# Vector-engine work of the up stage moved into PSUM banks, and the compressed branch set on every second step

**Profile.** The page is one execution under the profiler, slowest core; times in us unless marked ns, Lnnn a source line. Parts: engine busy times, 40 slices in busy tenths (PEclk is TensorE's granted clock), DMA queues, the critical chain, the costliest instruction groups (busy, mean ns, idle before and its releaser), DMA issues. The chain is left out here.

```text
span 1522.3 us, 19578 instructions
## 1 busy us (share of the span) xinstructions
PE 1417.6 (93%) x7318; PEld 1111.6 (73%) x7318; DVE 839.1 (55%) x1411; ACT 403.2 (26%) x891; POOL 660.0 (43%) x523
## 2 busy tenths in 40 slices
PE   5989979999999999998899789899999897999997
PEld 5779756778888888886787768666566686876675
DVE  4995557843433689999681353343455314136632
ACT  2000235533111211122110221134455302135420
POOL 4670513234665667778396336410000053642220
PEclk9996989999999999999899889999999998999998
DMA  5420200012243345555562312100000021310111
GB/s 197 145 91 14 70 28 29 29 56 70 97 163 112 97 139 192 193 193 170 184 203 83 118 43 90 61 29 14 15 0 1 28 84 57 97 59 29 43 42 56
DMA packets 37377, 130.24 MB, mean 86 GB/s; under 512 B 4400, under 2 KB 4656, under 8 KB 37040
## 3 DMA queue, kind: packets, MB, share of 16 engines
q1 hardware_dynamic: 27072, 94.16, 18.9%
q10 hardware_dynamic: 10224, 34.94, 6.5%
HBM read 126.98 MB, written 2.10 MB: 85 GB/s over the span
## 5 line engine op out<-in xcount | busy, mean ns | idle before, releaser
L934 POOL TENSOR_TENSOR wlo<-raw,whi 128x1024 fp32r<-128x1024 f32 x171 | 421.4, 2464 | 14.3
L930 POOL TENSOR_TENSOR whi<-raw,ones 128x2 fp32r<-128x2 f32 x171 | 52.9, 309 | 807.3 <-DMA raw<-in_w 807.2
L427 PE MATMUL bank<-ysplit,whi 128*128 128x512 f32 x960 | 298.1, 392 | 3.7 <-DVE ysplit L1905 3.7
L427 PE MATMUL bank<-hhi,whi 128*128 128x512 f32 x648 | 271.7, 419 | 9.6 <-DVE hlo L1428 5.8
L427 PE MATMUL bank<-hhi,wlo 128*128 128x512 f32 x648 | 258.3, 399 | 0.0
L427 PE MATMUL bank<-hlo,whi 128*128 128x512 f32 x648 | 258.3, 399 | 0.0
L427 PEld LDWEIGHTS bank<-ysplit,whi 128*128 128x128 f32 x960 | 179.7, 189 | 40.4 <-issue 4.1
L931 POOL TENSOR_SCALAR whi<-raw 128x1022 fp32r<-128x1022 f32 x171 | 191.5, 1120 | 0.0
L427 PE MATMUL bank<-ysplit,wlo 128*128 128x512 f32 x480 | 187.4, 390 | 0.0
L427 PEld LDWEIGHTS bank<-hhi,whi 128*128 128x128 f32 x648 | 125.1, 193 | 47.7 <-issue 13.0
L427 PEld LDWEIGHTS bank<-hhi,wlo 128*128 128x128 f32 x648 | 125.0, 193 | 27.6
(11 more groups left out here) (251 smaller groups left out, 2018.1 us busy)
## 6 DMA issues: line engine op xcount, KB each, us to landing
raw<-in_w SPq DMA_DIRECT2D x171, 512.0 KB, 3.5
arena<-in_ada ACTq DMA_DIRECT2D x48, 512.0 KB, 4.3
xbuf<-in_xT SPq DMA_DIRECT2D x8, 256.0 KB, 4.3
first<-in_w ACTq DMA_DIRECT2D x1, 2048.0 KB, 7.7
xbuf<-in_w ACTq DMA_DIRECT2D x1, 2048.0 KB, 8.0
xbuf<-in_xT ACTq DMA_DIRECT2D x8, 256.0 KB, 4.7
out_t<-xbuf SPq DMA_DIRECT2D x8, 256.0 KB, 2.2
first<-in_uq ACTq DMA_DIRECT2D x1, 768.0 KB, 7.1
```

Of the source, the lines that this page charges most:

```text
L427: m = mm(b[:, :], w[:, s, k * P:(k + 1) * P], x, start=(k == 0 and part == 0), stop=(k == DC - 1 and part == 2))
L930: g.tensor_tensor(whi[:, s, 0:2], raw[:, s, 0:2], ones[:, :], ALU.mult)
L934: g.tensor_tensor(wlo[:, s, :], raw[:, s, :], whi[:, s, :].bitcast(F32), ALU.subtract)\
```

**Timings so far.**

| | before |
|---|---|
| median of three runs | 1524.25 us |
| the profiled execution, its time and span | 1524.71 us, 1522.3 us |
| TensorE busy | 1417.6 us, 93% |
| VectorE busy | 839.1 us, 55% |
| ScalarE busy | 403.2 us, 26% |
| GpSimd busy | 660.0 us, 43% |
| mean granted clock of TensorE | 0.96 |

**Task.**

```python
def first_block(x, ...):                      # 512 tokens x 1024
    h = rms_norm(x, norm1_g)
    (q, k_c, v_c, k_s, v_s, k_w, v_w, g_nsa, u_conv, g_merge) = split(h @ w_in)
    # compressed branch: blocks of 32 tokens every 16, 31 of them, through a small MLP
    kc, vc = gelu(blk(k_c) @ ck1) @ ck2, gelu(blk(v_c) @ cv1) @ cv2
    o = g0 * softmax(q kc) vc + g1 * attn(q, k_s, v_s) + g2 * attn(q, k_w, v_w)
    z = causal_dwconv(a * sigmoid(gate), dw_w) + dw_b       # 512 channels, 31 taps
    ...
    x = x + (g_a * y_attn + g_b * y_conv) @ w_out
    return x + conv_ffn(rms_norm(x, norm2_g), ...)

def conv_ffn(h, w_up, dw_w, dw_b, w_down):
    u = causal_dwconv(h @ w_up, dw_w) + dw_b                # 5632 channels, 3 taps
    a, v = split(u, 2)
    return (silu(a) * v) @ w_down                           # 2816 -> 1024

c_act = silu(c)
mod = c_act @ ada_w[layer] + ada_b[layer]                   # 1024 -> 3072, layers 0 and 1
```

**Change tried.**

- The first taps of the long convolution that run ahead of the blocks of the compressed branch are 24 rather than 32 (`TAPS_FIRST`); the other eight go to the end of the list, which is worked off in the attention's steps.
- Scores, transposes and values of the compressed branch stand at steps 1, 3, 5, 7 / 5, 7, 9, 11 / 13, 15, 16, 17, with three buffers `cp`; its addition to the output and the split of the output stand at later steps.
- The up units rotate through six banks (`UP`). Banks 4 and 5 hold `cact`, the modulation's vector.
- The tanh goes into the bank of the pair's first unit, and the product is formed there; `ft` is gone.
- The modulation starts at unit 4 rather than 12, and each row block is two products of 128x512 with one operand in PSUM; the second half's sums go to `modp`. The eight row blocks left for the down stage come one per unit.
- The split of the first eight `fa` into high and low parts stands at every second unit from 20 to 34 rather than at the last eight.
- The first 18 down units take the banks in the order 2, 3, 6, 7, 4, 5, 1, 0, after a wait for the last row block in the up stage.

```diff
+CMP_S, CMP_TURN, CMP_O, N_HIGH = (1, 3, 5, 7), (5, 7, 9, 11), (13, 15, 16, 17), (18, 20, 28, 36)
-ADA_AT = 12
+ADA_AT = 4
+ADA_UP = 2 * FC - ADA_AT
+def fa_first(i):
+    return (i - 20) // 2 if 20 <= i < 36 and i % 2 == 0 else None
 def ada_late(i):
-    j = 2 * FC - ADA_AT + 2 * (i - DC)
-    return range(min(j, 6 * DC), min(j + 2, 6 * DC))
+    j = ADA_UP + i - DC
+    return range(j, j + 1) if j < 6 * DC else ()
+UP, CACT = (0, 1, 2, 3, 6, 7), (4, 5)
...
             for i in range(2 * FC):
                 part = unit("up", i, src=y_parts, first=(lambda k: dve_did.at(("n2lo", k))) if i == 0 else None,
-                            inline=False)
+                            inline=False, pool=UP)
...
+            pe.wait_ge(*dve_did.at(("ada", ADA_UP - 1)))
             for i in range(FC):
...
-                for n in range(DC if i < LATE else 0):
+                for n in (2, 3, 6, 7, 4, 5, 1, 0) if i < LATE else ():
...
             def ffn_tanh(j):
                 act.wait_ge(*dve_did.at(("ut", 2 * j)))
-                if j >= 2:
-                    act.wait_ge(*dve_did.at(("fs", j - 2)))
-                A(ft[:, j % 2, :], ua[:, (2 * j) % 4, :], ACT.Tanh, scale=0.5).then_inc(*act_did.up(("ft", j)))
+                A(bank.of(("up", 2 * j))[:, :], ua[:, (2 * j) % 4, :], ACT.Tanh, scale=0.5)\
+                    .then_inc(*act_did.up(("ft", j)))
...
-            TAPS_FIRST = 8
-            steps = [(k, c) for c in range(CC) for k in range(TAPS - 1, TAPS - 1 - TAPS_FIRST, -1)]
-            steps += [(k, c) for k in range(TAPS - 1 - TAPS_FIRST, -1, -1) for c in range(CC)]
+            TAPS_FIRST = (8, 8, 7, 1)
+            steps = [(k, c) for c in range(CC) for k in range(TAPS - 1, TAPS - 1 - TAPS_FIRST[c], -1)]
+            steps += [(k, c) for k in range(TAPS - 2, -1, -1) for c in range(CC) if k < TAPS - TAPS_FIRST[c]]
...
-                if 2 <= i < 2 + TT:
-                    cmp_max(i - 2)
+                if i in CMP_S:
+                    cmp_max(CMP_S.index(i))
...
-                if 3 <= i < 3 + TT:
-                    cmp_norm(i - 3)
+                if i - 2 in CMP_S:
+                    cmp_norm(CMP_S.index(i - 2))
...
             def ada_unit(j):
                 dve.wait_ge(*adaload[j % 2].at(j))
-                V.tensor_tensor_reduce(ada[:, j % 2, :], ada[:, j % 2, :], cact, 1.0, 0.0, ALU.mult, ALU.add,
-                                       modc[:, j // (3 * DC), j % (3 * DC):j % (3 * DC) + 1])\
-                    .then_inc(*dve_did.up(("ada", j)))
+                if j >= ADA_UP:
+                    V.tensor_tensor_reduce(ada[:, j % 2, :], ada[:, j % 2, :], cact, 1.0, 0.0, ALU.mult, ALU.add,
+                                           modc[:, j // (3 * DC), j % (3 * DC):j % (3 * DC) + 1])\
+                        .then_inc(*dve_did.up(("ada", j)))
+                    return
+                for half, acc in enumerate((modc, modp)):
+                    at = slice(half * 512, half * 512 + 512)
+                    V.tensor_tensor_reduce(ada[:, j % 2, at], bank.tiles[CACT[half]][:, :], ada[:, j % 2, at], 1.0, 0.0,
+                                           ALU.mult, ALU.add, acc[:, j // (3 * DC), j % (3 * DC):j % (3 * DC) + 1])\
+                        .then_inc(*dve_did.up(("ada", j) if half else ("ada0", j)))
...
-                bank.freed(("up", i), dve_did, ("ut", i))
+                if i % 2:
+                    bank.freed(("up", i), dve_did, ("ut", i))
             def ffn_mul(j):
                 dve.wait_ge(*act_did.at(("ft", j)))
-                sa, sv = (2 * j) % 4, (2 * j + 1) % 4
-                link(V.scalar_tensor_tensor(ft[:, j % 2, :], ft[:, j % 2, :], 1.0, ua[:, sa, :], ALU.add, ALU.mult))
-                V.tensor_tensor(fa[:, j, :], ft[:, j % 2, :], ua[:, sv, :], ALU.mult)\
-                    .then_inc(*dve_did.up(("fs", j)))
+                b, sa, sv = bank.of(("up", 2 * j)), (2 * j) % 4, (2 * j + 1) % 4
+                link(V.scalar_tensor_tensor(b[:, :], b[:, :], 1.0, ua[:, sa, :], ALU.add, ALU.mult))
+                V.tensor_tensor(fa[:, j, :], b[:, :], ua[:, sv, :], ALU.mult).then_inc(*dve_did.up(("fs", j)))
+                bank.freed(("up", 2 * j), dve_did, ("fs", j))
```

More of the change, by code:

```diff
@@ L247, in program @@
         nspread = area(T)
-        cp = area(512).rearrange("p (s n) -> p s n", s=2)
+        cp = area(768).rearrange("p (s n) -> p s n", s=3)
         ytmp = arena[:, tail:tail + T]
@@ L277, in program @@
         ua = chunks(area(4 * T), 4)
-        ft = chunks(area(2 * T), 2)
         ada = area(2 * D).rearrange("p (s n) -> p s n", s=2)
@@ L282, in program @@
         sqt = sb("sqt", [2, T])
-        modc = sb("modc", [2, 3 * DC])
+        modc, modp = sb("modc", [2, 3 * DC]), sb("modp", [2, 3 * DC])
         statf = stat[:].rearrange("p a b -> p (a b)")
@@ L543, in cmp_turn @@
                 for j in range(2):
-                    m = nc.tensor.transpose(b[:, j * P:(j + 1) * P], cp[:, qt % 2, j * P:(j + 1) * P], ident[:, :])
+                    m = nc.tensor.transpose(b[:, j * P:(j + 1) * P], cp[:, qt % 3, j * P:(j + 1) * P], ident[:, :])
                 m.then_inc(*pt_done.up(("cmp", qt)))
@@ L599, in _ @@
                     n_turn(i - 2)
-                if 4 <= i < 4 + TT:
-                    cmp_turn(i - 4)
-                if 2 <= i < 2 + TT:
-                    cmp_scores(i - 2)
+                if i in CMP_TURN:
+                    cmp_turn(CMP_TURN.index(i))
+                if i in CMP_S:
+                    cmp_scores(CMP_S.index(i))
                 if i % TT == 0:
@@ L611, in _ @@
                     n_spread((i - 6) // TT)
-                if 9 <= i < 13:
-                    cmp_values(i - 9)
+                if i in CMP_O:
+                    cmp_values(CMP_O.index(i))
             for i in range(1, DC):
@@ L1088, in cmp_exp @@
                 act.wait_ge(*sm_ready.at(("cmp", qt)))
-                A(cp[:, qt % 2, 0:256], cp[:, qt % 2, 0:256], ACT.Exp).then_inc(*p_ready.up(("cmp", qt)))
+                A(cp[:, qt % 3, 0:256], cp[:, qt % 3, 0:256], ACT.Exp).then_inc(*p_ready.up(("cmp", qt)))
             def cmp_copy(qt):
@@ L1118, in _ @@
                     n_copy(i - 2)
[L1119 to L1122, removed]
+                if i in CMP_TURN:
+                    cmp_copy(CMP_TURN.index(i))
+                if i in CMP_S:
+                    cmp_exp(CMP_S.index(i))
                 if i % TT == TT - 1 and i < n:
@@ L1126, in _ @@
                     n_spread_copy((i - 6) // TT)
[L1127 to L1130, removed]
+                if i in CMP_O:
+                    cmp_out(CMP_O.index(i))
+                if i in N_HIGH:
+                    o_high(N_HIGH.index(i))
             def gb_evac(i):
@@ L1205, in _ @@
                     ffn_tanh(i // 2 - 1)
-                if i >= 2 * FC - DC:
-                    fa_high(i - (2 * FC - DC))
+                if fa_first(i) is not None:
+                    fa_high(fa_first(i))
             ffn_tanh(FC - 1)
-            ada_load(2 * FC - ADA_AT + 1)
+            ada_load(ADA_UP + 1)
             for i in range(DC, FC):
@@ L1501, in _ @@
                 dve.wait_ge(*dve_did.at(("z", c)))
-                taps(TAPS_FIRST)
+                taps(TAPS_FIRST[c])
             blocks(0)
@@ L1556, in _ @@
             bank.freed("cmp2", dve_did, "cmp2")
+            taps(3)
+            q_low(2)
             taps(2)
-            q_low(2)
-            taps(3)
             q_low(3)
@@ L1594, in n_out, with n_add_cmp @@
                     link(V.tensor_tensor(nacc(i), nacc(i), hs[:, 0, :], ALU.add))
-                    dve.wait_ge(*act_did.at(("cmp", "o", i)))
-                    V.tensor_tensor(nacc(i), nacc(i), ncmp(i), ALU.add).then_inc(*dve_did.up(("N", "o", i)))
+            def n_add_cmp(i):
+                dve.wait_ge(*act_did.at(("cmp", "o", i)))
+                V.tensor_tensor(nacc(i), nacc(i), ncmp(i), ALU.add).then_inc(*dve_did.up(("N", "o", i)))
             def o_low(i):
@@ L1604, in cmp_max @@
                 x = 128 + qt * 8
-                S, c3 = bank.of(("S", "cmp", qt)), cp[:, qt % 2, :].rearrange("p (h n) -> p h n", h=HEADS)
+                S, c3 = bank.of(("S", "cmp", qt)), cp[:, qt % 3, :].rearrange("p (h n) -> p h n", h=HEADS)
                 dve.wait_ge(*s_done.at(("cmp", qt)))
-                if qt >= 2:
-                    dve.wait_ge(*pt_done.at(("cmp", qt - 2)))
+                if qt >= 3:
+                    dve.wait_ge(*pt_done.at(("cmp", qt - 3)))
                 link(V.tensor_tensor(c3, S[:, 0:256].rearrange("p (h n) -> p h n", h=HEADS),
@@ L1619, in cmp_norm @@
                 x = 128 + qt * 8
-                c3 = cp[:, qt % 2, :].rearrange("p (h n) -> p h n", h=HEADS)
+                c3 = cp[:, qt % 3, :].rearrange("p (h n) -> p h n", h=HEADS)
                 r = rinv[:, x:x + 8]
@@ L1670, in _ @@
                     n_max(i)
-                if 2 <= i < 2 + TT:
-                    cmp_max(i - 2)
+                if i in CMP_S:
```

(31 more changed lines are left out.)

**Forecast.** The prediction took TensorE to bound nearly the whole kernel, with gains only where it waits or runs at the lower clock. Gains of 10 to 11, 4.0 plus 2, and 7 us made about 23 us, giving 1501 us, range 1488 to 1514.

**Outcome.** Faster: a run takes 1.4% less time than it did.

The changed kernel takes 1501.53 us (median of six runs, 1496.68 to 1509.73) against 1524.15 us before: 22.6 us less, a ratio of 0.9856 with a 95% interval of 0.983 to 0.9882. The profiled execution took 1507.28 us, 5.7 us above the median; that of before took 1524.71 us, close to its median.

A forecast was written before the change was run, and what follows sets the result against it.

The forecast's parts named there:

- The turn from up to down: Between up and down stages: waits and low clock fall from 17 us to 6, saving 10 to 11 us.
- That VectorE keeps up: Up stage: with products and modulation vector in banks, a unit pair costs VectorE 9 to 10 us against TensorE's 11.
- The clock behind the first wait: Compressed branch's blocks: the 4.0 us wait goes, the 0.61 clock behind it mostly stays; 2 us for a later fall.
- The attention's steps: Compressed branch's steps, 190 to 228 us: twice the distance should help against latency, though eight taps come back; 7 us gained.
- this risk: Attention's steps: added taps make VectorE the limit and TensorE's clock falls; with a costly down-stage wait, 1530 us.

The follow-up runs named there:

- The up stage alone: The kernel before with only the up stage's part of the change, taps and attention's steps as before: 1512.72 us, ratio 0.9914.
- the taps alone: The kernel before with only the taps' order changed, 24 instead of 32 ahead of the compressed branch's blocks, eight in the attention's steps: 1512.49 us, ratio 0.9919.
- the taps ahead of the steps: The changed kernel with the eight deferred taps done ahead of q, where VectorE stands idle, instead of in the attention's steps: 1499.23 us, ratio to before 0.9825.
- new places alone: The kernel before with only the compressed branch's work moved to later attention steps, with three buffers; taps and up stage as before: 1525.27 us, ratio 0.9997.

**Why the total held while two of its three terms missed.**

The kernel gained 22.6 us, from 1524.15 to 1501.53 us. The prediction had 1501 us, but as the sum of other terms; that the total agrees is luck.

**The main cause.** About 20 us come from the 128 matmuls with which the compressed branch starts, and from the wait ahead of them. Before, VectorE did eight more taps of the long convolution first, its blocks came late, TensorE waited 4.0 us, its clock fell to 1.2 GHz (a granted clock of 0.50 in 120 to 134 us) and stayed there through all 128: 27.5 us. Now the blocks are ready, TensorE doesn't wait, and the same matmuls run at 2.4 GHz (a granted clock of 1.00 there) in 14.4 us. The first step of the attention starts at 157.5 instead of 177.4 us. With only the taps' order changed it started at 158.1 us, and the kernel took 1512.5 us, as the taps cost 7.5 us in the steps. With a wait of 4.5 us put back into the changed kernel, and nothing else, the matmuls took 27.5 us again and the kernel 1521.3 us, not distinguishable from the kernel before as measured beside it (ratio 0.9986, 0.9957 to 1.0014).

**The turn from up to down: the reason was right, the size a little too large.** The prediction put 10 to 11 us there: a wait of 11.7 us and 5 us of low clock would become a new wait of 3.7 us for the last row block of the modulation and 2.5 us of low clock. The turn fell from 21.2 to 12.0 us, 9.2 us. TensorE's waits at the turn, before:

```profile
722.59 0.77 PE L663 MATMUL bank<-hhi,whi 128*128 128x512 f32 x1 [7.54 <-DVE arena L1761]
...
728.32 0.79 PE L663 MATMUL bank<-hhi,whi 128*128 128x512 f32 x1 [4.11 <-DVE arena L1761]
```

After:

```profile
707.46 0.79 PE L670 MATMUL bank<-hhi,whi 128*128 128x512 f32 x1 [3.33 <-DVE modp L1755]
```

The waits gave 8.3 us (11.65 to 3.33) of the forecast 8. The low clock gave 0.9 us and not 2.5, since it had cost less before than counted: without the waits the turn took 9.5 us before and takes 8.7 us now, where its matmuls take an estimated 5.7 us at the full clock (25 starts, 0.227 us apart). So some 3.8 us were lost before and 3.0 us now. The forecast's 5 us came from the mean clock of a stretch (0.84) in which TensorE also stood idle. Behind the new wait 13 matmuls took 5.7 us at the half clock, where they take some 2.9 us at the full one. VectorE's timeline of the changed kernel shows the five operations that TensorE waits for after the last up unit:

```profile
704.17 0.70 DVE L1771 TENSOR_TENSOR bank<-bank,arena 128x512 f32<-128x512 f32 x1 [2.08 <-PE bank L434]
704.78 0.69 DVE L1788 SCALAR_TENSOR_TENSOR bank<-bank,arena 128x512 f32<-128x512 f32 x1
705.50 0.69 DVE L1789 TENSOR_TENSOR arena<-bank,arena 128x512 f32<-128x512 f32 x1
706.11 0.68 DVE L1755 CUSTOM_DVE_ANT_0 arena<-bank,arena 128x512 f32<-128x512 f32 x1
...
706.71 0.68 DVE L1755 CUSTOM_DVE_ANT_0 arena<-bank,arena 128x512 f32<-128x512 f32 x1
```

The up stage alone, without taps and steps, took 1512.7 us (ratio 0.9914, 0.9884 to 0.9944). That VectorE keeps up was forecast rightly. In 570 to 608 us, with one row block of the modulation per unit in both kernels, VectorE was busy 36.9 of 38 us before and 28.8 us now. The gate's product fell from 1.73 us with both operands in SBUF to 0.69 us with one in PSUM. The slowness goes with GpSimd's work, and not with SBUF alone: of the 22 gate products before, the 18 that one of GpSimd's subtractions (2.4 us and more) overlapped took 0.95 to 2.88 us, and the other four 0.67 or 0.68 us. The Trainium skill says on the page "SBUF — State Buffer", section "SBUF: two separate sides", that VectorE with two SBUF inputs and GpSimd lock each other out of a shared port pair for a whole instruction. The trace agrees, with these times and with `fa`'s low part, which still reads SBUF twice: in the changed kernel it took 0.68 us in each of its eight places in the up stage, clear of the subtractions, and 1.76 to 2.85 us in the 13 places of the down stage where one overlapped it.

**The clock behind the first wait: the step that failed.** Behind the wait of 4.0 us ahead of the compressed branch, the prediction saw a clock of 0.61 over 38 us and expected it "mostly to stay, because no wait lies inside that stretch and yet the clock does not come back"; it counted 2 us there, 6 us with the wait. That the clock doesn't rise during these matmuls says nothing on whether it falls during them. It did not fall in any of the three profiled executions without a wait ahead (the changed kernel, the taps alone, the taps ahead of the steps), and it fell in all five with a wait of 1.1 to 4.5 us. The clock was worth 13.1 us in the matmuls (27.5 - 14.4) and about 2.3 us in the unit behind them (19.9 - 4.5 - 13.1), not 2 us in all.

**The attention's steps: wrong in sign.** The prediction counted 7 us gained in the attention's 32 steps from the compressed branch's larger distance. It read the gain from one stretch, 190 to 228 us, put a loss in the later steps at nothing, and gave no price of its own to the eight taps that come back here. The steps grew from 152.6 to 161.6 us instead. Counted from the start of one step's scores to that of another's, in the profiled executions:

| steps | before, us | new places alone, us | taps' order alone, us | changed kernel, us | changed kernel, taps done ahead, us |
|---|---|---|---|---|---|
| 1 to 9 | 50.7 | 43.5 | 58.2 | 51.1 | 41.2 |
| 10 to 18 | 38.2 | 43.0 | 38.2 | 42.9 | 43.0 |
| 21 to 23 | 11.7 | 15.7 | 11.7 | 15.6 | 15.6 |

The remaining steps take the same in all five. So the gain was there, 7.1 us in the first nine steps with the new places alone, but some 9 us are lost again in later steps. That loss is the same in all five profiled executions with the new places and is missing in all three without them. In steps 21 to 23 with the new places alone, TensorE is idle 2.2 of 15.7 us and its clock is 0.89, against 0.1 of 11.7 us and 1.00 before. Which of the new places does this, no run shows. In sum the new placing changed nothing by itself: 1525.27 us, a ratio of 0.9997 (0.9964 to 1.0029).

The eight taps then cost 9.9 us in the first nine steps (51.1 against 41.2). The prediction had named this risk. In four profiled executions with the eight taps in the steps, these took 157.1 to 161.6 us, in four without them 151.9 to 154.2 us. How a tap too many costs is seen in the changed kernel. VectorE, in order:

```profile
177.17 4.16 DVE L1468 SCALAR_TENSOR_TENSOR arena<-first,arena 128x512 f32<-128x512 f32 x3
181.26 0.41 DVE L1579 CUSTOM_DVE_ANT_0 arena<-bank,arena 128x256 f32<-128x256 f32 x1
```

and TensorE behind it, at the branch's transposes and scores:

```profile
183.43 0.66 PE L551 MATMUL bank<-ident,arena 128*128 128x128 f32 x2 [4.56 <-ACT arena L1084]
183.74 2.75 PE L543 MATMUL bank<-split_r 128*128 128x64 f32 x12
```

Three taps stand ahead of the maxima (L1579). They take 1.4 us each, beside a subtraction of GpSimd of 2.8 us, where three others took 2.1 us together at 174 us. ScalarE's exponential and copy and TensorE's next work follow later. TensorE idles 4.6 us, and the 12 matmuls after it take 2.75 us where they take 1.5 us at the full clock. This step takes 13.9 us, and 7.5 us with the eight taps done earlier, in VectorE's idle time. The steps then took 151.9 us and the kernel 1499.2 us. That median is only 2.3 us below the changed kernel's, so how much of this a median execution loses is not settled.

In short: in the profiled executions about 20 us come from the clock and the wait at the compressed branch and 9 from the turn, 9 are lost in the steps and 3 in later stages, 17 us in all. The forecast was 6, 10 to 11 and 7 gained, 23 us. Two misses of opposite sign, 14 us too little and 16 us too much, nearly cancelled. The median gained 22.6 us, 5.7 us more than the two traces show; which of the terms differ in a median execution stays open.

**What to carry to other kernels.**

Price a wait of TensorE by what runs after it, not by its length: a wait ahead of a row of matmuls that don't bring the clock back made them take nearly twice as long (27.5 instead of 14.4 us), here 4 us of wait and 15 us of clock. If a stretch without waits shows a low clock, look at what stands just ahead of it before taking the clock as given. Work taken off a critical place on an engine must be put where that engine idles: in the traces, eight taps moved into the tight steps gave back about half of the 20 us that their moving had gained. And follow a gain to the end of its stage: 7 us won in nine steps were lost again in the steps behind them.

**What the runs showed of the hardware that was not expected.**

TensorE's clock held either level through the same work. The same 128 matmuls (128x62, fp32, each with its own weights) ran for 14.4 us at 2.4 GHz when dense units came straight before them, and for 27.5 us at 1.2 GHz when a wait of 3.9 to 4.5 us did. After a wait of 1.1 us, in one execution, they took 25.7 us, since part of the first 64 still ran at the higher level. The window of the kernel with the added wait shows TensorE busy without a break at the lower level:

```profile
120.00:134.00 14.00, 14.00 (x68) 14.00 (x67) 4.63 (x8) 0.00 (x0) 0.00 (x0) 0.50 0.00 1
```

The Trainium skill says on the page "TensorE: Matmul & The Clock Gate", section "What's actually happening", that "the default state is throttled, and activity releases the throttle". The fall after a wait agrees with it (4.0 us of wait, then a clock of 0.50). The release doesn't agree for these matmuls, and here the measurement decides: TensorE was busy 14.00 of 14.00 us and the clock stayed at 0.50. Behind the turn of the changed kernel, with dense 128x512 matmuls, it rose again (1.00 in 722 to 760 us).

Whether a wait shorter than 1.1 us is harmless was not tried.
